# Conv taps ahead of the second gate, sums of squares on ScalarE, and four smaller reorderings

## What was changed

- The modulation chunks of layer 0 come in another order, so that shift and scale of the same channels are complete in pairs; the input is scaled and split a pair at a time, and the last modulation chunk is multiplied after the first weight chunk of the projection is in the ring.
- In each half of the convolution the gate is computed before the value, and VectorE multiplies the value straight from PSUM. The taps of the first two channel tiles stand partly between the halves (24 tap instructions in layer 0, 12 in layer 1), and all taps are dealt out anew.
- ScalarE sums the squares of queries and keys by its accumulator, one call for each head's 64 columns. VectorE's reduction is gone.
- The variance and normalization of the convolution move into the attention rounds; the values' tiles go to the `d` banks.
- Recurrent mixer: the last four gate tiles are no longer copied but read by the gelu from PSUM, in the banks `a`, 6 and 7, and the output product takes its chunks 0, 2, 4 one at a time, then 6.
- Hybrid mixer: one of three taps of the values' convolution stands ahead of the normalization of queries and the scaling of keys, and two behind.

```diff
-TAPS = [[3, 3, 3, 3, 2, 2, 2, 2, 4, 4, 3], [1, 1, 1, 1, 3, 3, 3, 3, 4, 4, 7]]
+TAPS = [[14, 10, 9, 9, 9, 9, 7, 7, 7, 7, 12, 12, 12], [6, 6, 1, 1, 1, 1, 10, 10, 10, 10, 22, 23, 23]]
...
+ADA_ORDER = [0, 4, 1, 5, 2, 6, 3, 7]
+UNROLLED = 12
+MOD_BANKS = (4, 5, 4, 6)
...
-            cols("w_ada", l, 0, ADA_FIRST)
+            for c in ADA_ORDER[:-1]:
+                cols("w_ada", l, c * CC, 1)
+            cols("w_in", l, CONV_W, 1)
+            cols("w_ada", l, ADA_ORDER[-1] * CC, 1)
         for half in range(2):
+            if l or half:
+                cols("w_in", l, CONV_W + half * CC, 1)
             cols("w_in", l, half * CC, 1)
-            cols("w_in", l, CONV_W + half * CC, 1)
...
+        def z_root_at(segs):
+
+            return [2 + 3 * j for j in range(4)] if segs == 2 else [2, 3]
+
+        def z_normed_at(segs):
+
+            return [13 + 2 * m for m in range(CT)] if segs == 2 else [5 + m for m in range(CT)]
+
+        def z_split_at(segs):
+
+            return 21 if segs == 2 else 10
...
+                        c, pair = ADA_ORDER[s], s // 2
+                        if s % 2 == 0 and pair == 2:
+                            pe.wait_ge(gains_ready, 1)
                         pe.wait_ge(ada_saved, t.next("ada_saved"))
-                        for n in range(2 * s, 2 * s + 2):
-                            last = mm(psum[:, 4, 2 * n:2 * n + 2], mod_rows[:, n * P:n * P + P], con("pick"),
+                        for n in range(2 * c, 2 * c + 2):
+                            last = mm(psum[:, MOD_BANKS[pair], 2 * n:2 * n + 2], mod_rows[:, n * P:n * P + P], con("pick"),
                                       start=True, stop=True)
-                        return last
+                        if s % 2:
+                            last.then_inc(mods_done, t.one("mods_done"))
...
-                    for s in range(ADA_FIRST):
+                    for s in range(ADA_FIRST - 1):
...
-                    spread_row(ADA_FIRST - 1).then_inc(mods_done, t.one("mods_done"))
+                    spread_row(ADA_FIRST - 2)
+                    t.up("chunk")
+                    modulation(d_bank()[:, 0:CC], ada_last)
+                    spread_row(ADA_FIRST - 1)
+                    t.up("chunk", -2)
 
                 for half in range(2):
                     if half == 0:
-                        first_gemm(d_bank, hH, hL, TX)
+                        if l == 0:
+                            pe.wait_ge(gains_ready, 3)
+                        first_gemm(a_bank, hH, hL, TX, frees=2 if l == 0 else 1)
+                        t.up("chunk", 1 if l == 0 else 0)
                     else:
-                        gemm_T(d_bank, hH, hL, TX)
-                    gemm_T(a_bank, hH, hL, TX)
+                        gemm_T(a_bank, hH, hL, TX)
+                    gemm_T(d_bank, hH, hL, TX)
...
-                gemm_M(a_bank, hH, hL, 4)
+                gemm_M(d_bank, hH, hL, 4)
                 turn(7, 4)
-                gemm_M(a_bank, hH, hL, 4)
-                gemm_M(a_bank, hH, hL, 4)
-                column_sums(lambda k: zc[:, k, 0:TX], CT, TX, psum[:, 6, :], "zc_ready")
-                gemm_M(a_bank, hH, hL, 4, lambda: column_sums(
-                    lambda k: zsq[:, k, 0:TX], CT, TX, psum[:, 7, :], "zsq_ready"))
+                gemm_M(d_bank, hH, hL, 4)
+                gemm_M(d_bank, hH, hL, 4)
+                gemm_M(d_bank, hH, hL, 4, lambda: column_sums(
+                    lambda k: zc[:, k, 0:TX], CT, TX, psum[:, 6, :], "zc_ready"))
+
+                def z_square_sum(k):
+                    pe.wait_ge(zsq_ready, t.next("zsq_ready"))
+                    last = mm(psum[:, 7, 0:TX], ones, zsq[:, k, 0:TX], start=k == 0, stop=k == CT - 1)
+                    if k == CT - 1:
+                        last.then_inc(sums, t.one("sums"))
...
+                moved_a()
+                z_square_sum(0)
+                moved_d()
                 scores(0)
+                for k in range(1, CT):
+                    z_square_sum(k)
                 scores(1)
-                moved_a()
-                pe.wait_ge(z_normed, t.next("z_normed", CT))
                 f = 0
                 for i in range(len(units) + 2):
                     if i + 2 < len(units):
                         scores(i + 2)
                     if 1 <= i <= len(units):
                         turn_weights(i - 1)
+                    if i == 3:
+                        pe.wait_ge(root_ready, 2 + 3 * l)
...
             d_before["gates"] = t.n["d"]
-            for c in range(3):
-                gemm_T(d_bank, gH, gL, T)
+            gemm_T(d_bank, gH, gL, T)
+            gemm_T(a_bank, gH, gL, T)
+            last_gates = iter((6, 7))
+            gemm_T(lambda: psum[:, next(last_gates), :], gH, gL, T)
             moved_d()
             for tt in range(2):
                 for k in range(KT):
                     residual(k, tt)
-            for k0 in (0, 2):
+            for k0 in (0, 2, 4):
                 acc_chunks(xcH, xcL, [k0], ready="o_split")
-            acc_chunks(xcH, xcL, [4, 6], final=True, ready="o_split")
+            acc_chunks(xcH, xcL, [6], final=True, ready="o_split")
...
-                    chunk(2)
                     chunk(2, lambda i, b: gate_tile(gate_z, b, None, TX))
-                act.wait_ge(gate_used, t.at("gate"))
+                    chunk(2, None, -2 if l == 0 and half == 0 else 0)
+                act.wait_ge(d_free, bank_of_qk[l])
...
+                    if c:
+                        act.wait_ge(qk_root, t.at("qk_root"))
                     for tt in range(n):
                         t.up("g")
                         act.wait_ge(gemm_done, t.at("g"))
                         f(qs[:, c % 2, tt, :], psum[:, (bank + tt) % DB, 0:CC], ACT.Copy).then_inc(d_free, 1)
+                        act.wait_ge(d_free, bank + tt + 1)
+                        for g in range(CC // QK):
+                            r = slice(QK * g, QK * g + QK)
+                            last = f(qsq[:, tt, r], qs[:, c % 2, tt, r], ACT.Square,
+                                     accum_out=small[:, 4 * tt + g:4 * tt + g + 1])
+                    last.then_inc(qk_squared, t.one("qk_squared"))
                     bank += n
-                    act.wait_ge(d_free, bank)
-                    f(qsq[:, 0:n, :], qs[:, c % 2, 0:n, :], ACT.Square).then_inc(qk_squared, t.one("qk_squared"))
+                    act.wait_ge(qk_squared, t.at("qk_squared"))
+                    if c:
+                        act.wait_ge(qk_ready, 8 * l + c)
+                    f(small[:, 16:16 + 4 * n], small[:, 0:4 * n], ACT.Sqrt, bias=eps6, scale=1.0 / QK).then_inc(qk_root, t.one("qk_root"))
...
+                    if i == 0:
+                        root_of(psum[:, 7, :], TX, CONV_W, eps6)
+                    if i == z_split_at(segs):
+                        silu_z()
+                    if 1 <= i - z_split_at(segs) <= CT:
+                        high_z(i - z_split_at(segs) - 1)
...
+            def gelu(k):
+                if k < KT // 2:
                     act.wait_ge(gg_in, t.next("gg_in"))
-                    f(gg[:, k, :], gg[:, k, :], ACT.Gelu_apprx_tanh).then_inc(gelu_ready, t.one("gelu_ready"))
-
-            gelus(0)
+                    src = gg[:, k, :]
+                else:
+                    act.wait_ge(gemm_done, gates_at + k + 1 - KT // 2)
+                    src = (a_result() if k < 6 else psum[:, k, :])[:, 0:SEQ]
+                f(gg[:, k, :], src, ACT.Gelu_apprx_tanh).then_inc(gelu_ready, t.one("gelu_ready"))
+                if KT // 2 <= k < 6:
+                    act.wait_ge(gelu_ready, t.at("gelu_ready"))
+                    act.sem_inc(a_free, 1)
...
+                        if s in (3, 4, 6):
+                            set_pair((0, 1, None, 2)[s - 3])
+                        if s >= 5:
+                            h_low(2 * s - 10, TA)
+                            h_low(2 * s - 9, TA)
...
+                early = (TAPS[l][0] + TAPS[l][1]) // 2
+                tap_order = ([(tap, m) for pair in ((0, 1), (2, 3)) for tap in range(early) for m in pair]
+                             + [(tap, m) for tap in range(early, CONV_K) for m in range(CT)])
+                tap_done = {}
+
+                def conv_taps(part):
+                    at = sum(TAPS[l][:part])
+                    for tap, m in tap_order[at:at + TAPS[l][part]]:
+                        o, i = two(zc[:, m, 0:TX]), z[:, m, 0:segs, tap:tap + SEQ]
+                        wc = col("w_dw", (l * CT + m) * CONV_K + tap)
+                        if tap == 0:
+                            ins = ts(o, i, wc, col("b_dw", l * CT + m), ALU.mult, ALU.add)
+                        else:
+                            dve.wait_ge(conv_step, tap_done[m])
+                            ins = stt(o, i, wc, o, ALU.mult, ALU.add)
+                        if tap == CONV_K - 1:
+                            ins.then_inc(zc_ready, t.one("zc_ready"))
+                        else:
```

(174 more changed lines are left out.)

113 lines of the change are left out of this document (55 added, 58 removed).

## What the kernel has to compute

```python
def first_block(x, c, ctx, c_ctx, ...):            # per layer i
    sx1, ax1, gx1, sx2, ax2, gx2 = split(silu(c) @ w_ada[i] + b_ada[i], 6)
    hx = modulate(rmsnorm(x, norm1_g[i]), sx1, ax1)
    px = hx @ w_in[i]                               # conv | q | k | v | gates
    q_x = apply_rope(rmsnorm(q_x, q_norm_g[i]), cos, sin)
    attn_x = diff_attention(q_x, keys, vals, lam, attn_norm_g[i], lam_init)
    y_x = merge_branches(conv_x, attn_x, g_x, ...)
    x = x + gx1 * y_x                               # layer 0 does the same for the context
    x = x + gx2 * sqrelu_mlp(modulate(rmsnorm(x, norm2_g[i]), sx2, ax2), w_mlp1[i], w_mlp2[i])

def conformer_conv(u, w_dw, b_dw, ln_g, ln_b):
    z = u[..., :CONV_WIDTH] * sigmoid(u[..., CONV_WIDTH:])
    z = depthwise_conv(z, w_dw) + b_dw              # 31 taps, 512 channels
    return silu(layernorm(z, ln_g, ln_b))

def second_block(x, ...):                           # hybrid mixer, then recurrent mixer
    for layer in range(2):
        mix = (hybrid_mixer, recurrent_mixer)[layer](x, ...)
        x = layer_norm(DN_ALPHA * x + mix, ...)
        x = layer_norm(DN_ALPHA * x + sqrelu_mlp_2(x, ...), ...)

def recurrent_mixer(x, ...):
    xr, gate = split(x @ w_in, 2)
    h = rg_lru(causal_dwconv(xr, conv_w, conv_b), ...)
    return (h * gelu(gate)) @ w_out
```

## Baseline

| | before |
|---|---|
| time, median of 3 runs | 2174.09 us (2173.4 to 2175.98) |
| profiled execution: its own time | 2172.95 us |
| profiled execution: span of the trace | 2171.2 us |
| TensorE (PE) busy | 2041.7 us, 94% of the span |
| weight loads of TensorE (PEld) | 1797.3 us, 83% |
| VectorE (DVE) busy | 1403.8 us, 65% |
| ScalarE (ACT) busy | 977.3 us, 45% |
| GpSimd (POOL) busy | 161.0 us, 7% |
| chain that ended last | PE 76%, DVE 16%, ACT 5%, DMA 2% |

### Profiler output for the unedited kernel

The page is one execution under the profiler, slowest core; times in us unless marked ns, Lnnn a source line. Parts: engine busy times, 40 slices in busy tenths (PEclk is TensorE's granted clock), DMA queues, the critical chain, the costliest instruction groups (busy, mean ns, idle before and its releaser), DMA issues.

```text
span 2171.2 us, 35612 instructions
## 1 busy us (share of the span) xinstructions
PE 2041.7 (94%) x13834; PEld 1797.3 (83%) x13834; DVE 1403.8 (65%) x2190; ACT 977.3 (45%) x1590; POOL 161.0 (7%) x174
## 2 busy tenths in 40 slices
PE   5998799999899999989989989999999999979998
PEld 4898666888688888879967989999898998878997
DVE  5499798534455555578967667776756455775554
ACT  3334276323523232365356464445824444574442
POOL 0000000000010000000000003223120111000110
PEclk8999999999999999999999999999999999999999
DMA  7222166222122222224246545554202555443553
GB/s 295 98 78 78 59 239 228 97 97 95 61 97 97 97 97 97 97 98 137 78 154 217 186 144 185 183 193 173 104 21 78 177 190 193 158 154 118 191 180 110
DMA packets 40891, 294.51 MB, mean 136 GB/s; under 512 B 4544, under 2 KB 4544, under 8 KB 5456
## 3 DMA queue, kind: packets, MB, share of 16 engines
q1 hardware_dynamic: 40464, 290.73, 37.4%
q0 software_dynamic: 320, 2.26, 0.3%
HBM read 291.93 MB, written 1.05 MB: 135 GB/s over the span
## 4 chain that ended last, share of the span: by engine, by line
PE 76%; DVE 16%; ACT 5%; DMA 2%; issue 1%; POOL 0%; SPq 0%; ACTq 0%; DVEq 0%; POOLq 0%
PE psum L624 17%; PE psum L626 17%; PE psum L625 17%; DVE zc L2068 6%; PE psum L936 3%; PE psum L940 3%; PE psum L937 3%; DVE weights_lo L1845 3%; PE psum L1144 2%; PE psum L744 2%; PE psum L825 2%; PE psum L664 1%; PE psum L847 1%; ACT weights_hi L1281 1%; DMA raw_weights<-in_weights 1%; PE psum L665 1%
## 5 line engine op out<-in xcount | busy, mean ns | idle before, releaser
L1845 DVE TENSOR_TENSOR weights_lo<-raw_weights,weights_hi 128x2048 fp32r<-128x2048 f32 x225 | 512.5, 2290 | 173.1 <-ACT weights_hi L1281 172.7
L1281 ACT ACTIVATE weights_hi<-raw_weights 128x2048 fp32r<-128x2048 f32 x225 | 428.3, 1908 | 156.0 <-DMA raw_weights<-in_weights 149.4
L1916 DVE SCALAR_TENSOR_TENSOR xT<-psum,mods,xT 128x256 f32<-128x256 f32 x408 | 181.0, 479 | 199.5 <-PE psum L626 196.1
L624 PE MATMUL psum<-h_hi,weights_hi 128*128 128x512 f32 (+1 forms) x832 | 280.9, 338 | 0.3 <-ACT ff L1371 0.3
L626 PE MATMUL psum<-h_lo,weights_hi 128*128 128x512 f32 (+1 forms) x832 | 279.2, 336 | 0.0
L625 PE MATMUL psum<-h_hi,weights_lo 128*128 128x512 f32 (+1 forms) x832 | 277.7, 334 | 0.0
L2676 POOL TENSOR_TENSOR ffsq<-ff 128x256 f32<-128x256 f32 (+1 forms) x128 | 118.6, 928 | 1645.4 <-ACT ff L1371 1144.4
L624 PE MATMUL psum<-weights_hi,h_hi 128*128 128x256 f32 x704 | 199.5, 283 | 6.0 <-ACT val L1459 3.2
L625 PE MATMUL psum<-weights_lo,h_hi 128*128 128x256 f32 x704 | 196.5, 279 | 0.0
L626 PE MATMUL psum<-weights_hi,h_lo 128*128 128x256 f32 x704 | 196.3, 279 | 0.0
L624 PE MATMUL psum<-g_hi,weights_hi 128*128 128x256 f32 x688 | 193.5, 281 | 0.0
(11 more groups left out here) (415 smaller groups left out, 4262.2 us busy)
## 6 DMA issues: line engine op xcount, KB each, us to landing
raw_weights<-in_weights SPq DMA_DIRECT2D x273, 1024.0 KB, 4.8
staged_x<-in_x_rows SPq DMA_DIRECT2D x1, 2048.0 KB, 10.3
masks<-in_masks POOLq DMA_DIRECT2D x1, 1152.0 KB, 6.5
ln_rows<-in_ln_rows POOLq DMA_DIRECT2D x1, 1024.0 KB, 7.2
out<-outrow SPq DMA_DIRECT2D x4, 256.0 KB, 2.0
rows<-in_rows SPq DMA_DIRECT2D x1, 584.0 KB, 10.2
consts<-in_consts SPq DMA_DIRECT2D x1, 386.0 KB, 3.3
cols<-in_cols SPq DMA_DIRECT2D x1, 306.0 KB, 2.8
```

The lines of the kernel that those rows point to most:

```text
L624: mm(out, *pair(wh, vh), start=i == 0, stop=False)
L1281: f(w_hi[:, s, :], raw[:, s, :], ACT.Copy).then_inc(hi_done, 1)
L1845: tt_(w_lo[:, s, :], raw[:, s, :], w_hi[:, s, :].bitcast(F32), ALU.subtract).then_inc(lo_done, 1)
L1916: last = stt(xT[:, m, c], b[:, c], mods[:, l, which + m, v:v + 1], xT[:, m, c], ALU.mult, ALU.add)
```

## Timing with the edit

Change in run time: -2.5%.

The kernel took 2121.65 us (2117.67 to 2123.17, four runs) against 2175.03 us of the kernel before on the same chip: a ratio of 0.9749, 95% interval 0.9728 to 0.9769. The profiled execution took 2121.33 us, its span 2119.5 us.

A forecast was written before the change was run, and what follows sets the result against it. TensorE, 94% busy, was taken to carry the kernel, so only its waits or lower-clock time could return. Gains summed to 35 us, less 5 us for attention load: net 30 us, 2144 us, range 2131 to 2160.

The forecast's parts named there:

- The modulation chunks interleaved at the start: Start, first projection's 8.8 us wait for its last input split: half the input ready earlier, 4 us gained.
- Projection of layer 0: Layer 0's queries, keys and values: VectorE's convolution taps pace it; earlier taps and moved squares return 12 of 16.5 us idle.
- 3 us for the clock: Whole kernel, TensorE: shorter waits should also save some 3 us at the lower clock.
- Layer 1: 2 us for the wait on the taps: Layer 1's projection: the other wait on zc, for VectorE's taps, gives 2 us.
- The normalization moved into the attention rounds: Attention, both layers: 9 us back of 11.4 us waits; 5 us off for VectorE's load and ScalarE's table changes.
- Recurrent mixer: 5 us for the last two splits: Recurrent mixer's output: 6.0 us wait for two weight splits, only one left at the end, 5 us gained.
- The hybrid mixer's tap: Hybrid mixer, values' convolution: reordered tap counted as nothing, since VectorE's total there is unchanged.
- The way to a slower kernel: Queries and keys: ScalarE's squares, nearly 8 us a chunk, would set the pace; with heavier attention 2181 us; slower: chance 0.05.

## Looking back

### Why the prediction was right in direction and too small

The main cause is the one that the forecast named: in layer 0's projection stretch VectorE, held by the convolution's taps and the sums of squares, kept TensorE waiting. That stretch became 26.6 us shorter (215.9 to 189.3 us), half of the 51.7 us between the two profiled executions. With the old dealing of the taps and VectorE's sums of squares both put back, 20.2 us of it were lost again (kernel 2144.16 us). With the taps alone put back 7.6 us were lost (2126.42 us), with the sums alone 1.5 us (2124.18 us): the two parts stand in for each other, and neither is the cause by itself. Of the two kernels with VectorE's sums put back, which give VectorE the same work in the stretch (158.4 and 158.5 us), the one with taps between the gates was 18.7 us shorter there. Ahead of the first query chunk VectorE was busy for 31.2 of 45.8 us in it and for 17.6 of 46.8 us in the other, while TensorE worked on without a gap: the early taps fill time in which VectorE stood idle. The 6.4 us that were not lost with both put back were tested by no run. Waits of 3.2 and 1.1 us on ScalarE's copies of values and keys, which the kernel before has and that kernel has not, and 2.8 us of column sums moved behind the first scores would fit them.

Point by point:

- *The modulation chunks interleaved at the start, 4 us.* Right: 3.2 us between the two profiles (44.2 to 41.0 us), and TensorE's wait of 8.8 us for the split input is gone there. In the six other kernels that share this part the first projection began at 38.1 to 40.5 us, so the gain is 3 to 6 us.
- *Projection of layer 0: 12 of 16.5 us of idle time, and part of 3 us for the clock.* The mechanism was right, its size was not: 15 us at most were forecast where 26.6 came. All the gaps went, 17.1 us over the whole stretch. Besides, TensorE was busy 9.5 us less. The mean granted clock rose from 0.96 to 0.99 of full speed, which on 199 us of products is some 6 us (an estimate from those figures); a smaller part is the column sums of the squares, six of whose eight products moved behind the first scores and now take 2.8 us there. The forecast priced the clock over all waits at 3 us, a figure that no row shows, and kept back a quarter of the idle time without a row that asked for it.
- *Layer 1: 2 us for the wait on the taps.* This term was far too small, and its reason is not what made the gain. The projection stretch gained 9.7 us (156.7 to 146.9 us). TensorE's gaps in it fell from 8.4 to 3.0 us: waits of 2.4 us on the taps and 1.7 us on a key tile's copy went, and one of 2.3 us on the queries and keys fell to 0.8 us, of which the forecast took only the first. The other 4.4 us are less busy time of TensorE (column sums moved on, and a clock of 0.99 instead of 0.98). With the taps and the sums of squares put back in both layers only 1.6 us of the 9.7 were lost here (148.6 us), so most of this gain does not need them. It came with parts that no run undid: gate before value, the moved normalization, the values' banks.
- *The normalization moved into the attention rounds: 9 us back, 5 us lost for VectorE's load and ScalarE's table changes.* This step failed, in sign too: 4 us of gain were forecast, and the stretches behind the scores became 7.0 us longer. From layer 0's first scores to layer 1's projection the kernel is 6.2 us slower, in layer 1 it is 0.8 us slower at that place. The 9 us were to come from TensorE's waits on the exponentials, 11.4 us over both layers, but these fell only to 9.2 us. In layer 0's attention (before, then after) one long wait became three:

```profile
PE psum L825 <- ACT exB L1486: 6.5, 2, 6.3
...
PE psum L863 <- ACT exB L1542: 7.0, 3, 2.9
```

  The three are 2.75, 1.36 and 2.89 us. Ahead of the second and the third ScalarE loads its function tables twice, for the moved root and for the moved silu. Here is the third (start, us):

```profile
307.32 1.28 ACT L1526 ACT_TABLE_LOAD   x1
308.62 2.93 ACT L1526 ACTIVATE zc<-zc,cols 128x512 f32<-128x512 f32 x4
...
311.86 1.28 ACT L1542 ACT_TABLE_LOAD   x1
...
314.41 1.79 PE L863 MATMUL psum<-kT,qT 64*128 64x512 f32 x4 [2.89 <-ACT exB L1542]
```

  VectorE, 84 of 92 us busy before, now leads the rounds. The chain of waits of the changed kernel, from the first scores to the end of layer 0's attention, by line:

```profile
by line: DVE small L2247 16.3%; DVE exA L2260 7.9%; DVE exA L2258 7.6%; PE psum L863 6.4%; issue 6.2%; DVE ada_row L2284 4.6%; DVE qT L2265 4.1%; DMA raw_weights<-in_weights 4.1%; PE psum L766 3.4%; PE psum L885 3.0%; DVE small L2256 3.0%; 
```

  Before, the first five places there were TensorE's, with 17.0, 16.3, 14.3, 9.6 and 6.4%. But VectorE's work in this attention grew by only 2.1 us (100.26 to 102.40 us). The attention is 7.6 us longer: TensorE's gaps grew by 3.1 us (9.4 to 12.5) and its busy time by 4.5 us, of which 2.8 us are the moved column sums, a cost that the forecast left out and that the projection stretch saved. No run undid this part alone, so which of ScalarE and VectorE holds the rounds more is open.
- *Recurrent mixer: 5 us for the last two splits.* The mechanism holds, but it was one of at least two. The stretch gained 11.7 us. Joining the last two weight chunks again cost 4.2 us and brought a wait of 5.3 us back; copying the last gate tiles out of PSUM again cost 3.4 us and brought one of 4.5 us back, which the trace before showed as 5.2 us ahead of the residual products and the forecast left out. The remaining 4.1 us would fit the scans and gates taken two by two, which no run tried.
- *The hybrid mixer's tap: nothing, since VectorE's total there is unchanged.* This step failed: 7.0 us. The total does not matter, the order does. TensorE waited 4.9 us for the normalized queries while the taps that VectorE did first were not needed until later, and behind them VectorE had gaps. With all three taps put back ahead, the wait of 4.9 us (1.8 us in the changed kernel) and all of the 7.0 us came back: 3.2 us as gaps of TensorE, 3.8 us as slower products at a granted clock of 0.96 instead of 0.99. A kernel whose hybrid mixer was left as changed once took 3.1 us more there at a clock of 0.97, so the first part is the surer one.
- *The way to a slower kernel, ScalarE's accumulated squares at nearly 8 us a chunk.* It did not come. The price was taken as the sum of both instructions, 0.30 + 0.19 us, but they overlap. ScalarE in order of time (start, us):

```profile
134.13 0.26 ACT L1499 ACTIVATE qsq<-qs 128x64 f32<-128x64 f32 x1
134.29 0.19 ACT L1499 ACTIVATION_READ_ACCUMULATOR qsq<-qs 128x1 f32 x1
134.38 0.24 ACT L1499 ACTIVATE qsq<-qs 128x64 f32<-128x64 f32 x1
134.53 0.19 ACT L1499 ACTIVATION_READ_ACCUMULATOR qsq<-qs 128x1 f32 x1
```

  One begins every 0.24 us, so sixteen take 3.9 us, and ScalarE is busy for 103.8 of the stretch's 189.3 us.

In sum, but for rounding: 3.2 + 26.6 - 6.2 + 9.7 - 0.8 + 7.0 + 0.5 + 11.7 = 51.7 us. The forecast's 30 us came short by some 12 us in layer 0's projection, 8 us in layer 1's, 7 us in the recurrent mixer and 7 us at the hybrid tap. The attention, which it had as a gain of 4 us, took 7 us away and so hid a part of these misses.

### What to carry to other kernels

When one engine lags behind the one that sets the pace, look for its idle time upstream and fill that first: work moved there was worth 18.7 us where the lag was full, and 7.6 us once another cut had taken part of it. Measures against one lag need not add (1.5 and 7.6 us alone, 20.2 us together), so price them together, and undo them together as well as alone when testing. Look at every place where a part is used: putting the same two parts back lost most of the gain in layer 0 (20.2 of 26.6 us) and little of it in layer 1 (1.6 of 9.7 us). An engine's unchanged total is no reason to price a reordering at nothing: ask which of its results is waited for, and whether gaps lie behind it that can take the rest.

### What the runs showed of the hardware

A tap of the hybrid mixer (VectorE, both inputs in SBUF) took 480 ns as a rule, and up to 2565 ns. VectorE by line in the changed kernel (duration ns min/median/max, first and last start), then GpSimd in order of time:

```profile
L2462 DVE SCALAR_TENSOR_TENSOR cy<-cx,cols,cy x36: 474/480/2565, 1484.4 to 1543.0; 128x256 f32<-128x256 f32 x36
```
```profile
1533.63 2.46 POOL L2866 TENSOR_TENSOR mL<-amT,masks 128x1024 f32<-128x1024 f32 x1 [38.38 <-PE psum L1081]
1543.52 4.35 POOL L2866 TENSOR_TENSOR am<-amT,masks 128x1024 f32<-128x1024 f32 x1 [7.43 <-DVE cy L2462]
```

Four taps stand around the start of GpSimd's first product and took 3.76 us together, the eight behind it 3.25 us; the tap that began 0.18 us after GpSimd's product is the one of 2565 ns. In turn GpSimd's second product, which met a split of weights on VectorE, took 4.35 us against 2.46 us. The small product that VectorE began behind that split, while GpSimd's was still running, took 2.34 us; in the kernel with all three taps ahead, where none of GpSimd's ran beside it, it took 0.16 us:

```profile
1545.56 2.34 DVE L2487 TENSOR_TENSOR qprod<-qprod 128x8 f32<-128x8 f32 x1
...
1547.81 0.16 DVE L2487 TENSOR_TENSOR qprod<-qprod 128x8 f32<-128x8 f32 x1
```

The Trainium skill, in "SBUF — State Buffer", section "Who interferes with whom", says that a VectorE instruction with two SBUF inputs contends with a GpSimd instruction that reads SBUF, over a pair of ports held by one at a time. The trace agrees: 2565 ns against a median of 480 ns.
